# Block of two attentions, SwiGLU and a per-layer embedding on 8 cores: the last stage's normalised tiles are turned by transposing transfers

**Trace summary.** The page is one execution under the profiler, slowest core; times in us unless marked ns, Lnnn a source line. Parts: engine busy times, 40 slices in busy tenths (PEclk is TensorE's granted clock), DMA queues, the critical chain, the costliest instruction groups (busy, mean ns, idle before and its releaser), DMA issues.

```text
span 3071.8 us, 58540 instructions; the slowest of 8 cores (3057.7 to 3071.8 us)
## 1 busy us (share of the span) xinstructions
PE 2860.0 (93%) x20944; PEld 1592.4 (52%) x20944; DVE 1326.2 (43%) x2381; ACT 1288.6 (42%) x1753; POOL 572.9 (19%) x946
## 2 busy tenths in 40 slices
PE   5899989889999999999978999898899999999998
PEld 3345545555444448448443554455554444584583
DVE  4755435554336221222776553454543352212237
ACT  4255567885223110221462555688842231102124
POOL 4600011121101110111365000112211021011113
PEclk9999999999999999999999999999999999999999
DMA  8332321121434775565455223202014357646632
GB/s 176 76 83 53 72 27 29 29 41 29 42 40 110 94 102 66 77 84 80 139 146 123 54 51 56 41 29 40 17 34 38 47 129 93 95 61 83 91 54 110
DMA packets 262457, 218.25 MB, mean 71 GB/s; under 512 B 65570, under 2 KB 235554, under 8 KB 262180
## 3 DMA queue, kind: packets, MB, share of 16 engines
q0 software_dynamic: 230240, 113.00, 29.8%
q1 hardware_dynamic: 31940, 101.52, 10.4%
HBM read 290.77 MB, written 33.55 MB: 106 GB/s over the span
## 4 chain that ended last, share of the span: by engine, by line
PE 81%; DVE 7%; ACT 4%; issue 4%; DMA 2%; POOL 1%; DVEq 0%; ACTq 0%; POOLq 0%; SPq 0%
PE ps L470 58%; PE ps L712 7%; PE ps L687 4%; PE ps L637 3%; ACT pt L953 2%; PE ps L535 2%; PE ps L659 2%; PE ps L592 1%; DMA wslot<-w_ukv_v 1%; PE ps L458 1%; PE ps L514 1%; ACT pt L951 1%; DVE odf L1239 1%; DVE onm L1225 1%; DVE onm L1241 1%
## 5 line engine op out<-in xcount | busy, mean ns | idle before, releaser
L470 PE MATMUL ps<-h2T,wslot 128*128 128x512 bf16 x2816 | 612.7, 379 | 0.0
L953 ACT ACTIVATE pt<-ps 128x1024 bf16<-128x1024 f32 (+1 forms) x576 | 528.9, 982 | 117.0 <-PE ps L687 115.6
L470 PEld LDWEIGHTS ps<-h2T,wslot 128*128 128x128 bf16 x2816 | 274.3, 98 | 325.2
L470 PE MATMUL ps<-hT,wslot 128*128 128x512 bf16 x1792 | 414.3, 380 | 4.1 <-DVE QT L1151 3.6
L951 ACT ACTIVATE pt<-ps 128x1024 bf16<-128x1024 f32 (+1 forms) x320 | 276.1, 896 | 227.4 <-PE ps L637 178.6
L995 ACT ACTIVATE sg<-ps 128x512 f32<-128x512 f32 x176 | 105.3, 598 | 634.6 <-PE ps L470 634.5
L712 PE MATMUL ps<-V,pt 128*128 128x129 bf16 x4352 | 330.1, 223 | 5.9 <-POOL pt L1544 4.9
L470 PE MATMUL ps<-wslot,hid 128*128 128x256 bf16 x2816 | 309.7, 273 | 0.0
L712 PEld LDWEIGHTS ps<-V,pt 128*128 128x128 bf16 x4352 | 252.6, 99 | 102.3 <-issue 95.7
L1307 DVE TENSOR_TENSOR hid<-ps,sg 128x512 bf16<-128x512 f32 x176 | 121.6, 691 | 419.4 <-PE ps L470 419.4
L470 PEld LDWEIGHTS ps<-wslot,hid 128*128 128x128 bf16 x2816 | 275.1, 98 | 32.5
(11 more groups left out here) (155 smaller groups left out, 3355.3 us busy)
## 6 DMA issues: line engine op xcount, KB each, us to landing
wslot<-w_ffn_gate POOLq DMA_DIRECT2D x44, 512.0 KB, 6.3
wslot<-w_ffn_up POOLq DMA_DIRECT2D x44, 512.0 KB, 8.1
wslot<-w_ffn_down POOLq DMA_DIRECT2D x16, 1408.0 KB, 12.2
xsA<-x SPq DMA_DIRECT2D x32, 512.0 KB, 8.8
xsD<-x SPq DMA_DIRECT2D x32, 512.0 KB, 3.6
y<-ys SPq DMA_DIRECT2D x32, 512.0 KB, 2.6
scr<-stg SPq DMA_DIRECT2D x24, 512.0 KB, 2.8
rtab<-rope_tabs SPq DMA_DIRECT2D x32, 256.0 KB, 4.0
```

The source lines that it names most:

```text
L470: ins = e.matmul(out, lhsT=lh, rhs=rh, start=i == 0, stop=i == n - 1)
L953: e.activation(out=p[:].rearrange("p (m q) -> p m q", m=2)[:, :, 0:w], in_=pair(r).rearrange("p (m q) -> p m q", m=2)[:, :, 0:w], func=AF.Exp,
```

**Starting point.**

- median of 3 runs: 3078.34 us (3072.16 to 3311.55)
- the profiled execution, its own time: 3073.38 us
- its span, slowest core (3): 3071.8 us
- spans of the 8 cores: 3057.7 to 3071.8 us
- TensorE busy: 2860.0 us, 93% of the span
- VectorE, ScalarE, GpSimd busy: 43%, 42%, 19%
- granted TensorE clock, 8 cores: 0.984 to 0.987
- chain that ended last: PE 81%, DVE 7%, ACT 4%, issue 4%, DMA 2%, POOL 1%

**Task.**

```python
def rmsnorm(x, g):
    y = xf * lax.rsqrt(jnp.mean(xf * xf, axis=-1, keepdims=True) + NORM_EPS)
    return (y * g).astype(x.dtype)

h = rmsnorm(x, attn_norm)
...                                     # two attentions, gates, output projection
x = x + merged @ w_out
h = rmsnorm(x, ffn_norm)
hid = silu(h @ w_ffn_gate) * (h @ w_ffn_up)          # 2816 hidden channels
x = x + hid @ w_ffn_down
h = rmsnorm(x, ple_norm)
gate = sigmoid(h @ w_ple_gate + b_ple_gate)
x = x + (p @ w_ple) * gate
return rmsnorm(x, final_norm)
```

**Change tried.** For norm G the transposes of TensorE and the copies of ScalarE and VectorE are taken out. In their place SyncE issues one transposing transfer for each tile, from hnG to its columns of h2T (128x1024 bf16, 256 KB), once VectorE has written the tile. The last stage's matmuls wait for that transfer, as does the next writer of the same hnG buffer. The next sequence's gain and x loads on SyncE's queue stand behind the 16 transfers, and its latent constants also wait for the matmuls of tile 1. Norms A and E are as before.

```diff
--- before.py
+++ after.py
@@ -252,6 +252,7 @@
         d_gfb = sem("d_gfb")
         d_gG = sem("d_gG")
         d_y = [sem("d_y%d" % i) for i in range(2)]
+        d_hG = [sem("d_hG%d" % i) for i in range(2)]
         vs = sem("vs")
         ps = sem("ps")
         as_ = sem("as_")
@@ -433,6 +434,10 @@
         def xs_count(s, t):
 
             return 16 * (s * (3, 3, 3, 3, 2, 2)[t % 6] + t // 6 + 1)
+
+        def turned(e, s, t):
+
+            e.wait_ge(d_hG[t % 2], 16 * (8 * s + t // 2 + 1))
 
         def kq_last(s, h):
 
@@ -768,8 +773,6 @@
                         wait_w(("gu", s, half, fb))
                         if half == 0 and fb in PT_AT:
                             p_transposes(s, PT_AT.index(fb))
-                        if half == 1 and fb >= 3:
-                            transposes(("nG", s, fb - 3), s, "G", fb - 3)
                         for fc in range(2):
                             for tbh in range(2):
                                 tb = 2 * half + tbh
@@ -799,8 +802,6 @@
                             use(("dn", s, half, nq, tl), b)
                             group(bk(b)[:, 0:256], [(hid[:, f, tl * 128:(tl + 1) * 128], wd[:, f, :]) for f in range(NF)],
                                   full[b])
-                            if (half, nq) == (1, 3) and tl >= 2:
-                                transposes(("nG", s, 6 + tl), s, "G", 6 + tl)
                         w_last[("dn", s, half, nq)] = B.at[("dn", s, half, nq, 7)][:2]
 
             def p_transposes(s, g):
@@ -819,7 +820,7 @@
                 k = 0
                 for t in range(NT):
                     ts_ = slice(t * 128, (t + 1) * 128)
-                    wait_tile(("nG", s, t))
+                    turned(e, s, t)
                     for nh in range(2):
                         wpg, wpl = w[nh]
                         ns = slice(nh * 512, (nh + 1) * 512)
@@ -831,8 +832,6 @@
                         k += 2
                         use(("pl", s, t, nh), b)
                         group(bk(b), [(pT[:, c, ts_], wpl[:, c, :]) for c in range(2)], full[b])
-                    if t < 2:
-                        transposes(("nG", s, 14 + t), s, "G", 14 + t)
                 for nh in range(2):
                     w_last[("pg", s, nh)] = B.at[("pl", s, NT - 1, nh)][:2]
 
@@ -972,7 +971,7 @@
                         gone(("dn", s, 0, 3, 7))
                     else:
                         if t >= 2:
-                            filled(("nG", s, t - 2))
+                            turned(e, s, t - 2)
                 else:
                     gone(("dn", s, 1, 3, t - 8))
                     if t == 8:
@@ -999,12 +998,8 @@
                                 if half == 1 and (fc, tbh) == (0, 0):
                                     if 1 <= fb <= 8:
                                         square_g(s, fb - 1)
-                                    if fb >= 3 and fb % 2:
-                                        norm_out("G", s, fb - 3, h2T)
                 for t in range(8, NT):
                     square_g(s, t)
-                    if t >= 10 and t % 2 == 0:
-                        norm_out("G", s, t - 2, h2T)
 
             def act_g(s):
                 for t in range(NT + 1):
@@ -1018,8 +1013,6 @@
                     if t == NT and s + 1 < nseq:
                         square_a(s + 1, 0)
                         square_a(s + 1, 1)
-                    if t == 0:
-                        norm_out("G", s, 14, h2T)
                     if t > 0:
                         T = s * NT + t - 1
                         e.wait_ge(g_x3, 2 * (T + 1))
@@ -1067,7 +1060,10 @@
                 c = 4 * (T % 16)
                 e.wait_ge(n_rstd, T + 1)
                 if t >= 2:
-                    filled(("n" + st, s, t - 2))
+                    if st == "G":
+                        turned(e, s, t - 2)
+                    else:
+                        filled(("n" + st, s, t - 2))
                 e.scalar_tensor_tensor(out=hns[st][t % 2][:], in0=xsA[t % 6][:] if st == "A" else x1[:, t, :],
                                        scalar=nstat[:, c + 2:c + 3], in1=gbc[st][:], op0=ALU.mult,
                                        op1=ALU.mult).then_inc(n_hn, 1)
@@ -1314,8 +1310,6 @@
                                     b = filled(("pt", s, g))
                                     e.tensor_copy(out=pT[:, :, g * 512:(g + 1) * 512],
                                                   in_=ptr_bf.rearrange("p (c t) -> p c t", c=2)).then_inc(back[b], 1)
-                                if (fc, tbh) == (0, 0) and half == 1 and fb >= 4 and fb % 2 == 0:
-                                    norm_out("G", s, fb - 3, h2T)
                         if half == 1 and 1 <= fb <= 8:
                             if fb == 1:
                                 e.wait_ge(d_gG, 16 * (s + 1))
@@ -1329,8 +1323,6 @@
                             if (half, nq) == (1, 3):
                                 if tl:
                                     normed(s, "G", t - 1)
-                                if tl >= 3 and tl % 2:
-                                    norm_out("G", s, t - 2, h2T)
 
             def dve_g(s):
                 normed(s, "G", NT - 1)
@@ -1365,7 +1357,6 @@
                     gate(t, 1)
                     add(t, 0)
                     if t == 1:
-                        norm_out("G", s, 15, h2T)
                         e.wait_ge(d_gfb, 16 * (s + 1))
                     if t >= 2:
                         final(t - 2)
@@ -1647,6 +1638,10 @@
                 e.dma_start(out=lgb[:, 0:384], in_=qn_d.partition_broadcast(128)).then_inc(d_lgb, 16)
                 e.dma_start(out=lgb[:, 384:640], in_=kvn_d.partition_broadcast(128)).then_inc(d_lgb, 16)
                 e.dma_start(out=tkr[:], in_=tabt_d).then_inc(d_lgb, 16)
+
+            def turn(s, t):
+                e.wait_ge(n_hn, (s * 3 + NORM["G"]) * NT + t + 1)
+                e.dma_start_transpose(out=h2T[:, :, t * 128:(t + 1) * 128], in_=hnG[t % 2][:]).then_inc(d_hG[t % 2], 16)
 
             def load_consts():
                 e.dma_start(out=vecs[:], in_=vecs_d).then_inc(d_const, 16)
@@ -1698,14 +1693,19 @@
                     e.dma_start(out=xsD[t % 2][:], in_=x_d[s, t * 128:(t + 1) * 128, :]).then_inc(d_xsD[t % 2], 16)
                 filled(("pt", s, 3))
                 e.dma_start(out=gbcG[:], in_=g_ple_d.partition_broadcast(128)).then_inc(d_gG, 16)
+                for t in range(8):
+                    turn(s, t)
                 gone(("gu", s, 1, 10, 1, 1, 1))
                 e.dma_start(out=gfb[:], in_=g_fin_d.partition_broadcast(128)).then_inc(d_gfb, 16)
+                for t in range(8, NT):
+                    turn(s, t)
                 if s + 1 < nseq:
                     filled(("dn", s, 1, 3, 7))
                     e.dma_start(out=gbcA[:], in_=g_attn_d.partition_broadcast(128)).then_inc(d_gbc, 16)
                     for t in range(4):
                         load_x(s + 1, t)
-                    filled(("nG", s, NT - 1))
+                    turned(e, s, NT - 1)
+                    filled(("pl", s, 1, 1))
                     load_latent_consts()
                 for t in range(NT):
                     T = s * NT + t
```

**Predicted.** TensorE was taken to set the time, its chain almost all matmuls; 14.4 us of transposes plus 2 us of gaps made 16 us off, with transfers hidden, giving 3062 us, range 3051 to 3098.

**After the run.** Faster: a run takes 0.62% less time than it did.

The changed kernel takes 0.9938 of the time of before, 95% interval 0.9918 to 0.9957: 3053.49 to 3056.21 us where the kernel before takes about 3073. The profiled execution took 3056.21 us; its spans by core are 3035.7 to 3054.7 us (before 3057.7 to 3071.8), mean 3044.2 against 3064.9. Some executions of every kernel here run with a lower clock on one die or both and take 3107 to 3502 us; they are left out of every comparison.

A forecast was written before the change was run, and what follows sets the result against it.

The forecast's parts named there:

- The sum: Second feed-forward half and start of last stage: 32 x 0.45 = 14.4 us of transposes plus 2 us of gaps, 16 us off, 0.5%.
- small issue gaps: Beside the last down quarter: gaps of about 0.2 us and slightly longer transposes, some 6 per sequence, 2 us more.
- The copies of ScalarE and VectorE bring nothing of themselves: The copies that fall away were not on TensorE's chain of waits, so removing them gains nothing of itself.
- The gate and up blocks hide the transfers: In the gate and up blocks a tile comes only every 14 us, so its 256 KB transfer is hidden.
- A latency up to near 6 us stalls nothing in the last down quarter: Last down quarter: up to L near 6 us no stall; at 10 us about 13 us lost per sequence, about 3087 us.
- the forecast's reserve: Plain 512 KB transfers on the same queue land in 2.6 and 2.8 us; a transposing one may cost more.
- Three rounds of latency: Last down quarter: hnG 15 comes three rounds of L + 1.3 us after the ninth tile, about 1452 + 3(L + 1.3).
- the ring of 7 banks: Last down quarter: 7 banks, at 4.77 us for two groups, let TensorE run to about 1473 us.
- The size of the gain: Whole kernel: 16 us off, 0.5%, 3062 us expected; chance of staying within 2% 0.89.
- The way to the other side: Serial transfers of some 20 us; tile 15 some 75 us late in both sequences, about 3210 us; slower by over 2%: 0.10.

**Why the prediction was right, and what it left out.**

**The sum.** The forecast was 16 us off for the whole kernel: 14.4 us for 32 tiles at 0.45 us of transposes in TensorE's chain, and 2 us for small issue gaps beside them in the last down quarter. In the profile of the changed kernel the four stages that the change touches are 15.9 us shorter on the mean core (feed-forward 469.2 to 461.9 us in each sequence, last stage 75.9 to 75.4 and 75.1; "mean core" is the mean span of the 8 cores). Chain after: 150 us of matmuls without a break. This is the main cause of the measured outcome, and it is shown: with idle transposes put back on TensorE, and the transfers kept, the mean core goes from 3044.1 to 3058.7 us, 14.6 us for 32 x 0.45 = 14.4.

**The copies of ScalarE and VectorE bring nothing of themselves.** Nearly so, and this step has a small hole. With idle transposes put back the copies stay away, and the feed-forward is back at 468.1 us, 1.1 us short of the 469.2 before. The forecast had these as small gaps of TensorE, 2 us in all; in the profile before they are waits for a copy: three times in a sequence the transposes stand 0.2 us until ScalarE has copied the tile before, and show 0.61 us in place of 0.45. So the 2 us are there, but they come by the copies.

**The gate and up blocks hide the transfers.** Right: there a transfer lands in 5.0 to 9.2 us (median 5.3) and a tile comes every 14 us. With the transfers left out altogether the mean core takes 3043.1 us, 1 us less than the changed kernel's 3044.1; they are off the path.

**A latency up to near 6 us stalls nothing in the last down quarter.** Right for the kernel: landings there have a median of 4.1 us, VectorE waits 6.9 us for them in all, and TensorE doesn't stop on the slowest core (on core 0 it stands 1.8 us in sum). A plain 512 KB transfer on the same queue lands in 2.6 us; the transposing one of 256 KB has a median of 5.1 us, so the forecast's reserve, that a transposing one may cost more, was needed. Here are the instructions on hnG in that quarter, first sequence, slowest core of the changed kernel, with the waits and the landing:

```profile
L1067 DVE SCALAR_TENSOR_TENSOR hnG<-x,nstat,gbcG x8: 1269/1285/1296, 1446.4 to 1465.7; 128x1024 bf16<-128x1024 f32 x8
L1644 SPq DMA_TRANSPOSE h2T<-hnG x8: 1232/1248/1636, 1447.7 to 1467.1; - x8
...
  DMA h2T<-hnG: 6.9, 4
...
DMA to landing us min/median/max: 3.0/4.1/10.4
```

**Three rounds of latency, and only they, as the limit.** This step was too simple. The forecast counted the time until tile 15 is written against the ring of 7 banks. With every tile turned twice, one transfer to a spare place and one to its own, tile 15 was written only at 1470.6 us on the slowest core, three rounds of 7.8 us, and the mean core lost 10.9 us. But TensorE stood only 1.06 us for that; the ring carries it through two whole tiles of the last stage (1460.04 to 1470.28 us), a little further than counted. The limit is tighter in two places: each down eviction stands behind a hnG write in VectorE's order, so the banks of the first last-stage groups come free late (3.3 us on the slowest core), and the last transfers hold up SyncE's queue, one issue up to 7.58 us, so that the first store of y leaves late and VectorE waits for its buffer (4.3 us of TensorE's time). The second place is near in the changed kernel too: on one core VectorE waits 7.0 us for a store of y there, and TensorE 1.4 us for VectorE.

**The size of the gain.** Forecast 3062 us from a median of 3078, a ratio of 0.995; measured 0.9938, inside the range. Of the 6 to 9 us between 3062 and the measured 3053 to 3056, some 5 are in the starting value: with more runs the kernel before is at 3073. The step that is missing is the rest of the gain, which lies in the second sequence's attention, work that the change leaves as it was. In the profiles it is 5.0 us, of which some 2 are the long profiled execution before (mean core 3064.9 us against a median of 3062.6); over the runs it is 2.6 us. With the first sequence alone changed the mean core lost 11.9 us, 3.9 more than its stages account for; with the second alone 7.1 us, no more than its stages. The attention took 967.1 to 968.7 us in each of the five kernels whose first sequence was changed, also with TensorE's time put back, and 970.3 to 972.6 us in the three where it was not. TensorE's granted clock accounts for it: 20.8 to 23.5 us are lost to the clock in the three, 17.7 to 19.8 in the five, and without them the attention is 948.7 to 950.0 us in all eight. Delaying the next sequence's loads alone, as the change does, brought nothing (970.3 us; mean core 3063.0 us against 3062.6). Why the clock is lost less often is open.

**The way to the other side** (20 us for each transfer, one after another, 3210 us) didn't come: the longest landing in the trace of the slowest core is 10.4 us.

**What to carry to other kernels.**

In a stage where TensorE's chain is unbroken, moving 8 transposes of a tile to the DMA engines gives back their place in the chain, 0.45 us, and little for the copies that fall away: here 1.1 us a sequence, where TensorE had waited for one. It was worth doing here because each transfer had two tiles' time to land, as the tiles go through two buffers; look at the tightest place and count there what else shares the queue and the buffer. Doubling the suspected cost showed within one run how little of that margin was left.

**What the runs showed of the hardware.**

On the slowest core of the changed kernel a transposing transfer of 128x1024 bf16 inside the core's memory holds SyncE for 1.25 us (median) and lands in 3.0 to 10.4 us. The 32 of them are 296248 - 262457 = 33791 packets and 8.37 MB more on the page, 1056 packets of about 248 bytes each. With every tile turned twice they have the DMA engines to themselves for a while. Busy time by stretch of that run (PE, PEld, DVE, ACT, POOL, then PEclk, DMA share, GB/s):

```profile
1451.00:1456.00 5.00, 5.00 (x49) 4.49 (x47) 2.90 (x4) 1.15 (x2) 0.65 (x1) 1.00 0.91 178
```

At 91% busy they move 178 GB/s, while plain loads and stores of y beside one another reach 309 to 419 GB/s in the DMA view of the changed kernel a little later (columns are 1.25 us each, 1440 to 1490 us):

```profile
DMA  0059999999507850957399999999998999999982
GB/s 0 0 45 173 201 207 206 218 119 202 111 0 157 157 105 0 183 108 142 61 153 84 172 134 166 167 172 184 186 252 341 377 413 406 347 309 367 419 367 89
```

The Trainium skill, "Advanced Engine Details and Errata", section "X-Bar Transpose (TRN2)", says that transposing DMAs on this chip are as fast as regular ones and expects 350 to 400 GB/s. The trace disagrees for this shape, 178 GB/s, and the measurement decides. The Trainium skill, "DMA: Bandwidth & Descriptors", section "Specifications", has 512 bytes as the least transfer for line rate; the 248-byte packets lie under it, which fits the rate, but no run here changed their size.

On TensorE a transpose of 128x128 has a duration of 219 ns in the trace of the kernel before and takes 0.45 / 8 = 56 ns of the chain: for what it costs, read the chain and not the duration.
